# A mixture-of-experts block in which 64-token and 128-token experts take turns, with seven raw weight buffers and three split pairs

**Trace summary.** How to read it: one execution, slowest core, us unless ns; L and a number is a source line. 1 busy time by engine, 2 the same in 40 slices (tenths; PEclk the granted TensorE clock), 3 DMA queues, 4 the chain that set the end, 5 groups by cost and what they waited for, 6 DMA issues and landing times. The chain is left out here.

```text
span 923.4 us, 16008 instructions
## 1 busy us (share of the span) xinstructions
PE 785.2 (85%) x6416; PEld 643.8 (70%) x6416; DVE 527.7 (57%) x778; ACT 429.2 (46%) x758; POOL 222.3 (24%) x367
## 2 busy tenths in 40 slices
PE   3998997899879998799768888976999999988770
PEld 2678876899658996589748878865878888644330
DVE  2497565458643586545445446759999998300005
ACT  2475733347424474245723325455777786200000
POOL 3013071114501235112230012011843321111012
PEclk9999999999989999999898999987999999999995
DMA  9967468436673356824779316943889999899984
GB/s 311 291 211 212 104 164 189 117 86 172 161 175 98 102 144 154 210 75 133 227 204 247 115 48 208 327 198 104 311 320 364 416 406 387 316 418 419 418 334 148
DMA packets 182679, 208.80 MB, mean 226 GB/s; under 512 B 50703, under 2 KB 155832, under 8 KB 169674
## 3 DMA queue, kind: packets, MB, share of 16 engines
q1 hardware_dynamic: 180249, 203.54, 68.1%
q0 software_dynamic: 2352, 4.20, 1.4%
HBM read 190.64 MB, written 21.27 MB: 229 GB/s over the span
## 5 line engine op out<-in xcount | busy, mean ns | idle before, releaser
L2406 PE MATMUL bank<-hT,half_hi 128*128 128x256 f32 (+1 forms) x1024 | 230.7, 321 | 10.7 <-DVE half_lo L1693 4.4
L2406 PEld LDWEIGHTS bank<-hT,half_hi 128*128 128x128 f32 x1024 | 168.9, 194 | 27.2 <-issue 7.9
L2406 PE MATMUL bank<-hT,half_lo 128*128 128x256 f32 (+1 forms) x512 | 160.4, 313 | 0.0
L2139 DVE TENSOR_TENSOR w_lo<-raw,w_hi 128x2048 fp32r<-128x2048 f32 x54 | 131.1, 2449 | 22.4 <-ACT w_hi L1562 22.0
L1693 DVE TENSOR_TENSOR half_lo<-half_raw,half_hi 128x1024 fp32r<-128x1024 f32 x88 | 108.7, 1236 | 55.1 <-ACT half_hi L1121 54.4
L2406 PE MATMUL bank<-lane 64*64 64x64 f32 (+2 forms) x2096 | 101.2, 235 | 23.8 <-issue 12.1
L2406 PEld LDWEIGHTS bank<-lane 64*64 64x64 f32 (+2 forms) x2096 | 92.5, 146 | 33.5 <-issue 17.9
L1562 ACT CAST w_hi<-raw 128x2048 fp32r<-128x2048 f32 x54 | 102.9, 1910 | 22.9 <-PE bank L2406 14.1
L1121 ACT CAST half_hi<-half_raw 128x1024 fp32r<-128x1024 f32 x88 | 92.1, 1048 | 28.3 <-PE bank L2406 11.0
L2406 PEld LDWEIGHTS bank<-hT,half_lo 128*128 128x128 f32 x512 | 99.1, 194 | 5.5
L2406 PE MATMUL bank<-w_hi,window 128*128 128x512 f32 x256 | 83.0, 395 | 0.4 <-DVE w_lo L2139 0.4
(11 more groups left out here) (358 smaller groups left out, 1388.8 us busy)
## 6 DMA issues: line engine op xcount, KB each, us to landing
raw<-in_w_e_dram SPq DMA_DIRECT2D x96, 1024.0 KB, 8.7
half_raw<-in_w_in_dram SPq DMA_DIRECT2D x64, 512.0 KB, 5.1
half_raw<-in_w_ada_dram SPq DMA_DIRECT2D x32, 512.0 KB, 5.0
raw<-in_w_ada_dram SPq DMA_DIRECT2D x8, 1024.0 KB, 10.7
dense<-staged SPq DMA_DIRECT2D x32, 128.0 KB, 4.5
half_raw<-in_w_proj_a_dram SPq DMA_DIRECT2D x8, 512.0 KB, 5.4
half_raw<-in_w_proj_b_dram SPq DMA_DIRECT2D x8, 512.0 KB, 4.2
half_raw<-in_w_out_dram SPq DMA_DIRECT2D x8, 512.0 KB, 7.4
```

Source lines behind the costliest of these rows:

```text
L2139: dve.tensor_tensor(e_lo[k % WBUF][:, :], slots[n % SLOTS_AHEAD][:, :], e_hi[k % WBUF][:, :].bitcast(F32), ALU.subtract)\
L2406: return nc.tensor.matmul(dst, lhsT, rhs, start=start, stop=stop)
```

**Starting point.**

| | us |
|---|---|
| median of 3 runs | 922.21 (921.54 to 925.73) |
| the profiled execution, its own time | 925.12 |
| its span | 923.4 |
| TensorE busy in the span | 785.2 (85%) |
| VectorE busy | 527.7 (57%) |
| ScalarE busy | 429.2 (46%) |
| read from HBM | 190.64 MB, 208.80 MB moved in all |

**Reference program.**

```python
y = jnp.zeros_like(h)
for e in range(N_EXPERTS):                       # 16 experts, top 2 for each token
    y_e = (jax.nn.silu(h @ w1[e]) * (h @ w3[e])) @ w2[e]
    y = y + combine[:, e:e + 1] * y_e
```

**Modification.**

`WIDTH` becomes wide, wide, then six times narrow and wide, then wide, narrow: again nine wide and seven narrow places, the first two wide and the last narrow, but from expert 2 to expert 13 they take turns. The raw slots grow from five to seven and the split pairs shrink from four to three, so that thirteen 8 KB buffers are held in all in both versions. The three new raw slots lie behind the first four, where the half-size buffers of the earlier stages were, so load 4 now waits until all of these are used. In round 0 the split of unit 3 (`WBUF`) follows as the first of the round. `y_copy` now comes before the split of the fourth up unit. Four semaphores become two that are shared with the first loads.

```diff
--- before.py
+++ after.py
@@ -36,7 +36,7 @@
 DE = 512
 N = 512
 RING = 4
-SLOTS_AHEAD = 5
+SLOTS_AHEAD = 7
 SLOTS = P
 UNIT = 2048
 HALF = 1024
@@ -52,7 +52,7 @@
 WIDE, NARROW = P, P // 2
 FIXED = 2
 RANKED = EXPERTS - FIXED
-WIDTH = 9 * [WIDE] + 7 * [NARROW]
+WIDTH = [WIDE, WIDE] + 6 * [NARROW, WIDE] + [WIDE, NARROW]
 RANK_AT = [WIDTH[FIXED:q + 1].count(WIDE) if WIDTH[q] == WIDE else WIDTH[FIXED:].count(WIDE) + WIDTH[FIXED:q + 1].count(NARROW)
            for q in range(FIXED, EXPERTS)]
 assert all(TOP * SEQ // r <= NARROW for r, w in zip(RANK_AT, WIDTH[FIXED:]) if w == NARROW) and WIDTH[-1] == NARROW
@@ -223,9 +223,11 @@
         late_most = nc.alloc_sbuf_tensor_at("late_most", [P, 2], F32, offset=HIGH_AT + 13 * D + 512)
         w_lo4 = nc.alloc_sbuf_tensor_at("w_lo4", [P, UNIT], F32R, offset=VEC_AT + 4 * D)
         FIFTH_AT = (nc.sbuf_base + 31) // 32 * 32
-        slots = raw + [nc.alloc_sbuf_tensor_at("raw4", [P, UNIT], F32, offset=FIFTH_AT)]
-        e_hi = [w_hi3, w_hi[0], w_hi[1], w_hi4]
-        e_lo = [w_lo3, w_lo[0], w_lo[1], w_lo4]
+        w_lo5 = nc.alloc_sbuf_tensor_at("w_lo5", [P, UNIT], F32R, offset=FIFTH_AT)
+        slots = raw + [nc.alloc_sbuf_tensor_at(f"raw{r}", [P, UNIT], F32, offset=RAW_AT + 4 * UNIT * r)
+                       for r in range(RING, SLOTS_AHEAD)]
+        e_hi = [w_hi3, w_hi4, w_lo[1]]
+        e_lo = [w_lo3, w_lo4, w_lo5]
 
         def part(at, n=1):
             if at >= 20:
@@ -342,8 +344,8 @@
             "p_sum p_masked up_sum u_updated inverse_placed "
             "step_ready ks_sum r_ready qs_sum qs_copied vnew_sum vnew_copied intra_sum o_part "
             "s_sum s_ready pair_free o_squared o_power o_scaled o_pair_turned o_gated o_rounded gated_ready stored "
-            "landed_mix landed_v landed_u landed_branch_gate landed_ada landed_xlat "
-            "landed_router landed_final "
+            "landed_mix landed_v landed_u landed_branch_gate landed_ada "
+            "landed_router "
             " mix_copied v_moments v_power v_normed mix_sum sgu_ready branch_acted sgu_rounded sgu_split "
             " branch_a_ready merged_ready merged_rounded merged_split "
             "ada_taken ada_copied ada_folded ada_stored "
@@ -483,7 +485,7 @@
         for chunk in range(2):
             for q in range(4):
                 add(WO_AT, (chunk, q), out_v[:, 2 * q:2 * q + 2, chunk * N:chunk * N + N])
-        EXPERT_AFTER = [PB_AT[7] + 1] + 3 * [len(UNITS)]
+        EXPERT_AFTER = [PB_AT[7] + 1] + 2 * [len(UNITS)]
 
         def queue_split():
             if len(SPLITS) < len(UNITS):
@@ -537,7 +539,7 @@
         PER_TURN = len(TURN_UNITS)
         ALL_UNITS = 6 * EXPERTS
         LAST_WINDOW = TOP * SEQ - P
-        WBUF = 4
+        WBUF = 3
 
         STREAM = []
         for q in range(EXPERTS):
@@ -564,8 +566,7 @@
         def wide_ahead(q):
 
 
-            first = UP_FIRST[q] + WBUF
-            down = [n for n in (first, first + 1) if q and n in SPLIT_UNITS]
+            down = [n for n in (DOWN_FIRST[q - 1], DOWN_FIRST[q - 1] + 1) if q and n in SPLIT_UNITS]
             up = [n for n in range(UP_FIRST[q + 1] if q + 1 < EXPERTS else len(STREAM), len(STREAM))[:4] if n in SPLIT_UNITS]
             return down, up
 
@@ -792,7 +793,7 @@
                 after_split(m)
             load_gate_b()
             sp.wait_ge(s["sgu_split"], 4)
-            load(x_lat, x[0].rearrange("(t p) n -> p t n", p=P), s["landed_xlat"])
+            load(x_lat, x[0].rearrange("(t p) n -> p t n", p=P), s["landed_x"])
 
             for n in range(SPLITS[PA_AT[7] + 2] + HRING + 1, len(HALVES)):
                 if n == SPLITS[WO_AT[0, 2]]:
@@ -816,6 +817,8 @@
                 if q == len(expert):
                     expert.append(sp.value_load(order_int[0:1, q:q + 1], min_val=FIXED, max_val=EXPERTS - 1))
                 before = n - SLOTS_AHEAD
+                if n == RING:
+                    sp.wait_ge(s["half_used"], len(UNITS))
                 if before >= 0 and before in SPLIT_UNITS:
                     sp.wait_ge(s["unit_split"], SPLIT_UNITS.index(before) + 1)
                 elif before >= 0:
@@ -826,7 +829,7 @@
                     src = v[:, bass.ds(expert[q] * 2 + half_, 1), :]
                 load(slots[n % SLOTS_AHEAD][:, :].unsqueeze(1), src, landed[n % SLOTS_AHEAD])
             sp.wait_ge(s["h2_ready"], 2)
-            load(ada_vec[:, 0, :], final_g.partition_broadcast(P), s["landed_final"])
+            load(ada_vec[:, 0, :], final_g.partition_broadcast(P), s["landed_ctx"])
             sp.wait_ge(s["y_copied"], 2 * EXPERTS)
             for nh in range(2):
                 sp.dma_start(y_dram[LISTED:FIRST_TURN, nh * N:nh * N + N], y_out[1][NARROW * nh:NARROW * nh + NARROW, 0:N])\
@@ -1574,7 +1577,7 @@
             h2_high(0)
             act.wait_ge(s["logits_step"], 1)
             act.activation(score[:, :, :], score[:, :, :], ACT.Exp, scale=-1.0).then_inc(s["logits_step"], 1)
-            for n in range(1, 4):
+            for n in range(1, WBUF):
                 expert_high(n)
             h2_high(1)
 
@@ -1621,18 +1624,18 @@
                 for n in down[1:]:
                     expert_high(n)
                 if q == 0:
+                    expert_high(WBUF)
                     expert_high(up[0])
                 silu(q)
                 for n in up[1 if q == 0 else 0:3]:
                     expert_high(n)
                 if q and WIDTH[q - 1] == WIDE:
                     y_copy(q - 1, 0)
-                for n in up[3:]:
-                    expert_high(n)
-                if q and WIDTH[q - 1] == WIDE:
                     y_copy(q - 1, 1)
                 elif q:
                     narrow_copy(q - 1)
+                for n in up[3:]:
+                    expert_high(n)
             narrow_copy(EXPERTS - 1)
 
             def expert_turn(i):
@@ -2148,7 +2151,7 @@
                 dve.tensor_tensor(h2[:, t, n:n + N], x_lat[:, t, n:n + N], ada_vec[:, 2, n:n + N], ALU.mult)\
                     .then_inc(s["x1_ready"], 1)
 
-            dve.wait_ge(s["landed_xlat"], 16)
+            dve.wait_ge(s["landed_x"], 32)
             dve.wait_ge(s["half_used"], WO_AT[0, 3] + 1)
             attended(0, 0)
             low(WO_AT[1, 2])
@@ -2271,7 +2274,6 @@
             expert_low(2)
             gather_low(3)
             gather_low(6)
-            expert_low(3)
             order_experts()
 
             def place_rows():
@@ -2344,7 +2346,9 @@
                     narrow_act(q - 1)
                 for n in down[1:]:
                     expert_low(n)
-                early = 2 if q == 0 else 1 if WIDTH[q] == WIDE else 0
+                if q == 0:
+                    expert_low(WBUF)
+                early = 1 if WIDTH[q] == WIDE else 0
                 for n in up[:early]:
                     expert_low(n)
                 act_product(q)
@@ -2393,7 +2397,7 @@
                 dve.wait_ge(second_rows[t], 16)
                 own.after(weigh(1, t))
                 dve.tensor_tensor(x_lat[:, t, :], x_lat[:, t, :], y_tok[:, 1, t, :], ALU.add).then_inc(s["x2_ready"], 1)
-            dve.wait_ge(s["landed_final"], 16)
+            dve.wait_ge(s["landed_ctx"], 32)
             for t in range(2):
                 dve.wait_ge(s["x2_power"], t + 1)
                 dve.scalar_tensor_tensor(out=x_lat[:, t, :], in0=x_lat[:, t, :], scalar=x_stat[:, 2, 2 + t:3 + t],
```

**Outcome.** New time over old: 0.9916, so faster.

The changed kernel takes 915.11 us in the median of 15 runs against 922.21 of 15 runs of the kernel before: ratio 0.9916, 95% interval 0.9896 to 0.9936. By the ratio that is 7.7 us less (6 to 10), faster by more than 0.5%, where 11.7 us less was forecast. The profiled execution has a span of 911.8 us and a time of its own of 913.37, for 923.4 and 925.12 before. In it ScalarE's last copy before the experts began 2.8 us earlier than in the profile of before (638.01 against 640.80). In the profile of the same kernel again it began at 644.04, so such a difference says nothing of the change, and the spans alone say too much; from here on times are counted from the copy of expert 0's y, which ends round 1.

A forecast was written before the change was run, and what follows sets the result against it. TensorE bound wide rounds and the DMA queue narrow ones; alternating leaves the queue as limit. Expert 14's copy 13.1 us earlier less 1.4 for its wide store gives 11.7 us, median 910.5; range 903 to 919.

The forecast's parts named there:

- The queue becomes the limit for the alternating part: Experts 2 to 13: a pair costs the queue 30.6 us and TensorE 28.8, leaving TensorE 1.8 us to lose.
- Rounds 0 and 1: First two wide rounds: stay TensorE's, with a 0.5 us stall and 0.2 for handovers; round 1 ends at 670.3.
- Seven slots are enough, with 4.2 us to spare: Raw slots: loads waiting for a pair's last two narrow down units still go out 4.2 us early; no queue pause.
- the rival in which the queue pauses at the two narrow down units: Two pauses a pair at loads waiting for those units, 12 of 2.3 us cost 27 us: 938; chance 0.07.
- Three pairs cost nothing: Split pairs: loop 2.47 us a unit against TensorE's 2.75; slowest subtraction costs 1.7 us a pair, within the free 1.8.
- 79 x 2.55 = 201.5 us: Weight loads of units 17 to 95 without pause from 674.4, so unit 95 lands at 875.9.
- I take 2.55: Queue time in us per weight unit in the alternating part, between 2.517 (saturated narrow rounds) and 2.608 (wide-half mean).
- the queue runs slower: Rival for the load stream: wide stores make a unit 2.608 us, time 915.1; chance 0.12.
- Pairs of 31 us at full DMA share: Sign set in advance: alternating pairs of 31 us and more at full DMA share mean the forecast rate is wrong.
- The end: Last chain, through expert 14's store: copy 13.1 us earlier, wide store lands in 5.6 us against 4.2, losing 1.4.

**Why the prediction was right, and where it was mis-sized.**

Point by point:

- **The queue becomes the limit for the alternating part: shown.** A third of the products of six experts taken away changed nothing; a wait of TensorE for `act_low` once a pair (0.5 to 2.9 us, the last until 829.82) is what the steady state looks like, as forecast. After that the last rounds are TensorE's: expert 14's copy follows expert 13's by 13.7 us, where 13.5 was forecast.
- **Rounds 0 and 1: right.** The forecast had round 1 end 0.6 us later than the copy at 669.74. Counted from ScalarE's last copy before the experts it ended 0.3 later (667.26 - 638.01 = 29.25 against 669.74 - 640.80 = 28.94).
- **Seven slots are enough, with 4.2 us to spare: right, 4.5.** What the forecast did not see is how near the other side was. It priced the rival in which the queue pauses at the two narrow down units at 27 us, 938, and gave it 0.07. The same kernel with five slots is that rival, at 942. Only the slots keep the changed kernel from it, so the new order and the new buffers have to be judged together.
- **Three pairs cost nothing: no cost seen in the alternating order, wrong as a rule.** TensorE waited 1.3 us in all for subtractions of weight units, and with five slots the fourth pair was not seen. Where wide rounds follow each other three pairs cost 0.4 us a round.
- **The term that was mis-sized: the stream, "79 x 2.55 = 201.5 us" at full rate from 674.4 on.** Expert 14's copy followed expert 0's by 214.9 us (214.5 in the profile of the same kernel again), and the forecast had 879.1 - 670.3 = 208.8, so it came 6.1 us late. Unit 74, for which TensorE waited last, was 5.7 us late: 824.94 - 667.26 = 157.7 us after expert 0's copy, and 674.4 + 58 x 2.55 - 670.3 = 152.0 by the forecast. This has two parts.
  - At unit 26 the stream was 2.3 us late already (31.9 against 674.4 + 10 x 2.55 - 670.3 = 29.6). The forecast let the queue run at full rate from its first byte; from 670 to 680 us it moved 331 GB/s, which at 419 is 2.1 us lost. SyncE issued the first four of these loads at 669.29, 670.87, 673.42 and 675.15, one for each narrow unit that TensorE had used. That this is why the rate was low was not tried by itself. The stores' bytes are not the main reason: without them unit 26 still came 31.4 us after the copy (698.88 - 667.50).
  - From unit 26 to unit 74 it lost 3.3 us more: "I take 2.55" measured 2.62, over the forecast's upper bound of 2.608. The experiment with the stores says why. Without their rows a unit took 2.53, close to the 2.517 of the narrow rounds before; the rest, 0.09 for a unit, is the stores' bytes. The forecast took its rate from the old narrow rounds and allowed 0.033 us a unit for larger stores. Those rounds hold only the emptiest experts: 0.29 MB of stores for four of them, while eight stores in the alternating part moved 1.60 MB.

  The rate of 419 GB/s was right; nothing was allowed for the restart and too little for the stores' bytes. The rival "the queue runs slower" had this sign and a chance of 0.12. That its time, 915.1 us, is the measured median is luck: its 4.6 us are too few for the stream, and it leaves out what the end gave back. Pairs of 31 us at full DMA share were a sign that the forecast set for its rate being wrong, and at 31.0 on average they are just that.
- **The end: mis-sized the other way.** The wide store was taken at 5.6 us to landing and landed in 3.4, with no load beside it. From the copy of expert 14 to the end of the span it took 911.8 - 882.2 = 29.6 us; 30.7 before, and about 32.6 by the forecast. That gives back 3.0 us. 11.7 - 6.1 + 3.0 + 0.3 from round 1 = 8.9, which is, but for rounding, the 11.6 us between the spans less the 2.8 of the earlier start. So two errors of opposite sign partly cancelled in the total, which is luck. The ratio gives 7.7, and its interval holds 8.9.

What stays open: why the store and the gather after it were 1.6 us shorter together than before. That no loads were under way does not account for the store's part: in the old order with the new buffers expert 14's store was issued beside the last loads (297 GB/s from 896 to 898 us) and landed in 3.0 us, the shortest of all, while without the stores' rows it landed in 3.8 us with no load beside it. Whether a fourth pair would help with seven slots could not be tried, since there is no room for it.

**What to carry to other kernels.**

When one part of a stream is bound by compute and another by loads, mixing the two pays only if there are enough buffers for loads to go on through the part in which none comes free: take the load that is issued after the longest gap between two frees, and see by how much its time to landing exceeds that with an empty queue. What is left is to spare, and it has to cover a late consumer too: with six slots this count leaves 1.9 us, and the queue still ran short. Here the same order gave a ratio of 1.02 with five slots, 0.996 with six and 0.991 with seven. When the queue becomes the limit, cost it by all its bytes in that stretch, the small stores too, and not by the pace of a stretch that has few of them.

**What the runs showed of the hardware that was not expected.**

A wait for the queue can cost TensorE twice. TensorE in the changed kernel at the end of two such waits, then two stretches (TensorE busy, granted clock, DMA share, GB/s):

```profile
735.54 0.50 PE L2410 MATMUL bank<-w_hi,act_hi 128*128 128x512 f32 x1 [2.91 <-DVE act_lo L2336]
...
798.96 0.50 PE L2410 MATMUL bank<-w_hi,act_hi 128*128 128x512 f32 x1 [2.77 <-DVE act_lo L2336]
...
737.00:739.00 2.00, 2.00 (x6) 0.50 1.02 422
...
741.00:743.00 2.00, 2.00 (x11) 1.00 1.02 422
```

After 2.91 us without work the granted clock fell to 0.50, 1.2 GHz, and from 736.2 to 739.2 us the matmuls came 0.43 us apart, where they come 0.23 apart at 2.4 GHz. By 741 it was back. After the wait of 2.77 us in the same profile it stayed at 1.00. It fell once in the changed kernel's profile, twice in that of the same kernel again, and four times without the third product; with these seven slots the rate showed no dip like those with six (321 to 342 GB/s in 5 us). With six slots it fell three times, at 710, 775 and 835 us, followed each time by such a dip; in both kernels with five slots the mean granted clock from 660 to 870 us was 0.93 and 0.94, against 0.99. In these two the rate dips in the alternating part, to 270 and 291 GB/s between 700 and 704 us, before the clock first falls there, after 706 and 710 us, so the pauses begin without it. The order of events fits a loop: a late load makes TensorE wait, the wait lowers its clock, the slower TensorE frees its slots later, and the next loads go out late. What the clock adds to the pauses was not measured by itself.

The Trainium skill's page "DMA: Bandwidth & Descriptors", in its section on where 436 GB/s comes from, puts the HBM side of a core at about 358 GB/s, half of a stack's 716, and has it bind for transfers between HBM and SBUF. The trace does not agree for a core that runs alone: the changed kernel holds 419 GB/s from 699 to 825 us.
